# Branch A's third quarter ahead of V, V scaled and mixed by halves, and early loads gated, in a hybrid decoder block on eight cores

## The chip, the cores and the metric

The kernel runs on all 8 cores of one Trainium2 chip. Each core computes 64 of the 512 tokens from its own copy of the weights, with no exchange between cores. The metric is the time in microseconds (us) of the slowest core, as the device measures it.

## What is computed

The reference is one decoder block with two mixers side by side and a convolutional FFN behind them, all in float32. Cut to what matters here:

```python
n = rms_norm(h, norm1_w[l])
proj = n @ w_in[l]
z, xbc, dt_raw, uv, gates = jnp.split(proj, [...], axis=-1)
y_a = ssd_branch(z, xbc, dt_raw, ...)            # branch A: Mamba-2 scan, 2048 channels
y_b = sgu_branch(uv + uv_b[l], v_ln_w[l], v_ln_b[l], w_spatial[l], b_spatial[l])
g_a, g_b = jnp.split(jax.nn.sigmoid(gates + b_gate[l]), 2, axis=-1)
p_a = y_a @ w_branch[l, :SSD_D_INNER]
p_b = y_b @ w_branch[l, SSD_D_INNER:]
h = h + (g_a * p_a + g_b * p_b) @ w_out[l]
n = rms_norm(h, norm2_w[l])
up = causal_dwconv(n @ w_up[l], conv_f_w[l], conv_f_b[l])
a_up, v_up = jnp.split(up, 2, axis=-1)
h = h + (jax.nn.silu(a_up) * v_up) @ w_down[l]
return rms_norm(h, final_norm_w)
```

`sgu_branch` is u * (W v + b): u and v are gelu of two halves of uv, v is layer-normed over its 1024 columns, and W mixes positions within a chunk, one lower-triangular 128x128 matrix for each of 8 column groups.

## The kernel before

**Units.** All large weights are cut into 85 units of 128 x 2048 float32 (1 MB). `ORDER` (line 54) names them in the order in which both SyncE loads them and TensorE uses them: B and C, then for each of four groups j the gate z and the input X of the scan, between them u (the SGU's u), gb and ga (the gates), then pa (branch A's output projection, `pa{c}{q}`: column half c, quarter q of the 2048 channels), V (the SGU's v, two column halves c of two units each), pb, wo, up and down. The units lie in a ring of 15 SBUF slots (`raw`, `LOADS = 15`). SyncE (lines 317 to 348) issues the load of unit u once unit u - 15 is used, which TensorE tells by the semaphore `units_done`; `HELD` makes the loads for units X11 to z21 and X21 to z31 wait for the last of each stretch, so that they come in two bursts.

**Two kinds of units.** B, X and V are wide: they are split on the fly into a high and a low part (ScalarE line 422, VectorE line 610) and multiplied over 512 columns in three products (lines 1008 to 1010 for B and X, 1216 to 1223 for V). All others are narrow: `window` (line 1031) issues 32 matmuls of 66 columns for a unit, straight from `raw`; the trace shows each of these float32 matmuls as two, so a unit is x64 there. Each has a weight load of its own.

**The stretch that is changed.** After X31, the last X unit, TensorE runs pa00, the scan of group 2, pa10, pa01, pa11, then V00, V01, V10, V11 with the decay rows, transposes and scan of group 3 between them, then pa02, `spatial_rows(0)`, pa12, `spatial_rows(1)`, pa03, mix0, mix1, pa13, the sum of squares ysq, and pb00. `branch_a(c, q)` waits for `ys_ready` of q + 1, the scan output of group q, which VectorE finishes at line 786 and keeps in `ys[q % 3]`.

**V on the other engines.** `v_rows(c)` takes a column half of V out of PSUM (VectorE 826 to 830, ScalarE 561 and 564, with the GELU); `v_stats(c)` takes its statistics. After V11 VectorE computes ul = u * ln_w (line 851, two products), the second statistics, mean and variance; GpSimd takes the root; then line 860 scales va (128 rows) and vb (64 rows) over all 1024 columns, each adding one to `v_ready`. Then VectorE reads the results of `spatial_rows(c)` (PSUM jobs r0, r1; line 865), builds qu in six steps, gates pa0 (line 801), and gates the mixes (873, 875), which gives `yb_ready` for pb.

**PSUM jobs.** `JOBS` lists small PSUM results in order: ..., r0, r1, mix0, mix1, ysq, yrow, ... They take two banks in turn: `job()` waits until the job two places earlier has been read (`aux_free`). mix0 so takes the bank of r0, and mix1 that of r1.

Of the kernel before, what the change touches and what calls it, by code (L numbers as in the profile page):

```python
# [8 lines left out]
ALU = mybir.AluOpType  # L9
# [4 lines left out]
W = 512  # L14
# [34 lines left out]
C_LNW, C_LNB = C_SKIP + 16, C_SKIP + 24  # L49
# [3 lines left out]
FG = KF // 2  # L53
ORDER = ["B0", "B1", "C0", "C1", "z00", "z01", "X00", "X01", "u00", "u01", "u10", "u11", "z10", "z11", "X10", "X11",
# [3 lines left out]
for _i in range(2, FG):  # L58
    ORDER += [f"up{_i}:0", f"up{_i}:1", f"down{_i - 2}"]
# [1 line left out]
U = {name: n for n, name in enumerate(ORDER)}  # L61
NU = len(ORDER)
SPLIT = ["B0", "B1"] + [f"X{j}{half}" for j in range(NG) for half in range(2)] + ["V00", "V01", "V10", "V11"]


BURSTS = [("X11", "z21"), ("X21", "z31")]
# [40 lines left out]
def build_program(nc):  # L107
# [16 lines left out]
    with ExitStack() as ctx:  # L124
# [30 lines left out]
        rsy = sb("rsy", [P, 8])  # L155
# [161 lines left out]
        @block.sync  # L317
        def _(sp_eng):
            sp_eng.dma_start(par[:, :], chan).then_inc(par_in, 16)
            for u in range(NU):  # L320
                if u >= LOADS:
                    sp_eng.wait_ge(units_done, HELD.get(u - LOADS, u - LOADS) + 1)
                if u < 2:
                    for i, part in enumerate(QUARTERS):
                        k = 4 * u + i
                        sp_eng.dma_start(loaded_unit(u)[:, part], units[u, :, part]).then_inc(quarter_in[k], 16)
                        sp_eng.dma_start(xk(k), x_cols[:, k, :]).then_inc(x_in[k], 16)  # L327
                elif u >= HALVED:
                    sp_eng.dma_start(loaded_unit(u)[:, FIRST], units[u, :, FIRST]).then_inc(quarter_in[u - HALVED], 16)
                    sp_eng.dma_start(loaded_unit(u)[:, SECOND], units[u, :, SECOND]).then_inc(loaded[u % LOADS], 16)  # L330
                else:
                    sp_eng.dma_start(loaded_unit(u), units[u]).then_inc(loaded[u % LOADS], 16)
                if u == 0:
                    sp_eng.dma_start(wdt, w_dt).then_inc(wdt_in, 16)
                if u == 1:
                    sp_eng.dma_start(valid[:, :], valid_in).then_inc(small_in, 16)
                    sp_eng.dma_start(flat(heads), heads_in.rearrange("a n -> (a n)")
                                     .partition_broadcast(P)).then_inc(small_in, 16)
                if u == U["B1"] + LOADS:
                    sp_eng.dma_start(v_bias[:, :], bias_in.partition_broadcast(P)).then_inc(bias_in_place, 16)  # L340
                if u == U["V11"] + LOADS:
                    sp_eng.dma_start(xt.rearrange("p g t -> p (g t)"), x_win).then_inc(xt_in, 16)
                if u == U["pb00"] + LOADS:
                    wait_bank(sp_eng, f"off{NG - 1}")
                    sp_eng.dma_start(fnw, final_in.partition_broadcast(OWN)).then_inc(fnw_in, 16)
            for c in range(2):
                sp_eng.wait_ge(final[c], 1)
            sp_eng.dma_start(out, down).then_inc(stored, 16)
            sp_eng.wait_ge(stored, 16)
# [249 lines left out]
        def _(dve):  # L599
# [247 lines left out]
            lo_to(8 * NG + 24)  # L847
            v_stats(0)
            v_rows(1)
            for c in range(2):  # L850
                k = st.mark(V.tensor_tensor(half(ul, c), half(ut, c), cols(C_LNW + 4 * c), ALU.mult))
            st.wait(v_stats(1))
            for i, (v, n) in enumerate(two_tiles):
                st.link(V.bn_aggr(bna[0:n, i, :], bns[0:n, i, :, :].rearrange("p a b -> p (a b)")))
# [1 line left out]
            V.tensor_scalar(msy[0:64, 2:3], bna[0:64, 1, 1:2], 1.0, LN_EPS, ALU.mult, ALU.add).then_inc(msq_ready, 1)  # L856
            add_y_square(NG - 1)
            dve.wait_ge(rst_ready, 2)
            for i, (v, n) in enumerate(two_tiles):
                V.tensor_scalar(v[0:n, :], v[0:n, :], bna[0:n, i, 0:1], rsy[0:n, 1 + i:2 + i], ALU.subtract,  # L860
                                ALU.mult).then_inc(v_ready, 1)
            dve.wait_ge(late_in, 48)
            for c in range(2):
                wait_bank(dve, f"r{c}")
# [93 lines left out]
        def _(pe):  # L958
# [239 lines left out]
            branch_a(1, 0)  # L1198
            branch_a(0, 1)
            branch_a(1, 1)  # L1200

            def v_unit(c, half, between=lambda kk: None):

# [36 lines left out]
                MM(b[:, 0:BLOCK4], ones[0:64, :], side(sp2), start=False, stop=True).then_inc(aux_ready, 1)  # L1240

            v_unit(1, 1)
            branch_a(0, 2)
            spatial_rows(0)
            branch_a(1, 2)
            spatial_rows(1)
            branch_a(0, 3)

            def mix(c):
                b = job(f"mix{c}")  # L1250
                pe.wait_ge(v_ready, 2)
                for i, (v, s) in enumerate(((va, sp), (vb, sp2))):
                    for g in range(4):
                        for t in range(2):
                            at_d = (4 * c + g) * P + t * 64
                            ins = MM(b[t * 64:(t + 1) * 64, g * ROWS:(g + 1) * ROWS], v[:, at_d:at_d + 64],
                                     s[:, 4 * c + g, :], start=g == 0 and i == 0, stop=g == 3 and i == 1)
                ins.then_inc(aux_ready, 1)

            mix(0)  # L1260
            mix(1)
            branch_a(1, 3)

            def square_sums(name, src, n):
                b = job(name)
# [155 lines left out]
```

## Time and profile before

| | us |
|---|---|
| median of 2 runs | 389.19 (387.96 to 390.42) |
| the profiled execution, its own time | 393.65 |
| span of its slowest core, core 4 | 391.6 |
| spans of the other cores | 381.3 to 387.4 |
| TensorE busy on core 4 | 350.2 |

All rows below are of core 4 of that one execution unless they say otherwise. Times count from the first instruction of the span. "issue" is idle time that no semaphore in the profile explains. A matmul's end is modelled, so busy time on TensorE says that it had work, not that it ran at its peak.

### The profile page before, as it was taken

Reading aid. Unit: us, or ns where it says so; the run is one execution under the profiler, and the core shown is the slowest. Engines: PE = TensorE matmul, PEld = TensorE weight load, DVE = VectorE, ACT = ScalarE, POOL = GpSimd, SP = SyncE. Lnnn points to the kernel's source line nnn. Section 1 sums busy time; section 2 is a strip of 40 time slices with the busy share of each in tenths; the row PEclk is TensorE's granted clock in tenths of the full one; section 3 lists DMA queues with packets and bytes.
Section 4 is the critical chain, followed back from the end, with each engine's and each line's share of the span. In section 5 each row is a group of like instructions: output and inputs, shape, how many; then the busy total and the mean of one; then the engine's idle time right before and its main releaser. Section 6 shows DMA issues by size and latency. Waiting matters only on the chain.

```text
span 391.6 us, 11238 instructions; the slowest of 8 cores (381.3 to 391.6 us)
## 1 busy us (share of the span) xinstructions
PE 350.2 (89%) x5098; PEld 296.2 (76%) x5098; DVE 185.2 (47%) x368; ACT 122.7 (31%) x214; POOL 25.7 (7%) x44
## 2 busy tenths in 40 slices
PE   4999799999999999999999799997954699789891
PEld 4776788886988998889988787787954687666870
DVE  2585929174012771239424878792201064224353
ACT  3742527346621453115821545310000020000003
POOL 1021002012000100001000100100000010000000
PEclk9899878888888888888889989997989969898998
DMA  7999999998923007980299977887899979999201
GB/s 160 251 322 340 327 326 331 372 319 273 312 95 107 3 3 229 331 300 4 97 295 332 346 219 271 232 259 274 196 316 337 301 247 317 336 342 380 103 3 27
DMA packets 15983, 94.30 MB, mean 241 GB/s; under 512 B 2048, under 2 KB 2304, under 8 KB 5568
## 3 DMA queue, kind: packets, MB, share of 16 engines
q1 hardware_dynamic: 15568, 92.92, 72.7%
q10 hardware_dynamic: 368, 0.68, 0.8%
q8 instruction: 40, 0.66, 0.7%
q14 instruction: 7, 0.06, 0.0%
HBM read 93.32 MB, written 0.26 MB: 239 GB/s over the span
## 4 chain that ended last, share of the span: by engine, by line
PE 84%; issue 8%; DMA 2%; SPq 2%; ACT 1%; DVE 1%; POOLq 0%; POOL 0%; DVEq 0%
PE narrow L1031 34%; PE wide L1008 9%; PE wide L1009 9%; PE wide L1010 9%; PE wide L1321 4%; PE aux L1140 2%; DMA cwin<-w_dt 2%; PE aux L1155 2%; PE aux L1120 1%; PE wide L1216 1%; PE wide L988 1%; PE wide L986 1%; PE wide L987 1%; PE aux L1094 1%; SPq L327 1%
## 5 line engine op out<-in xcount | busy, mean ns | idle before, releaser
L1031 PE MATMUL narrow<-late,raw 128*64 128x66 f32 x1920 | 68.7, 237 | 20.6 <-issue 19.7
L1031 PEld LDWEIGHTS narrow<-late,raw 128*64 128x64 f32 x1920 | 67.3, 151 | 25.5 <-issue 24.3
L610 DVE TENSOR_TENSOR wlo<-raw,whi 128x512 fp32r<-128x512 f32 x56 | 39.4, 711 | 72.2 <-ACT whi L422 72.2
L1008 PE MATMUL wide<-t,whi 128*128 128x512 f32 x144 | 63.8, 443 | 3.1 <-DVE t L628 3.1
L1009 PE MATMUL wide<-t,whi 128*128 128x512 f32 x144 | 61.0, 424 | 0.0
L1010 PE MATMUL wide<-t,wlo 128*128 128x512 f32 x144 | 60.8, 422 | 0.0
L422 ACT ACTIVATE whi<-raw 128x512 fp32r<-128x512 f32 x56 | 34.6, 627 | 76.0 <-PE wide L1010 57.6
L1031 PEld LDWEIGHTS narrow<-nwin,raw 128*64 128x64 f32 x1408 | 49.6, 156 | 6.9 <-issue 6.8
L1031 PE MATMUL narrow<-nwin,raw 128*64 128x66 f32 (+1 forms) x1408 | 51.7, 243 | 2.0 <-issue 2.0
L669 DVE SCALAR_TENSOR_TENSOR xs<-wide,par,xs 128x511 f32<-128x511 f32 (+2 forms) x60 | 40.1, 743 | 0.0
L1008 PEld LDWEIGHTS wide<-t,whi 128*128 128x128 f32 x144 | 30.4, 211 | 10.5 <-issue 4.7
L1010 PEld LDWEIGHTS wide<-t,wlo 128*128 128x128 f32 x144 | 30.4, 211 | 6.4
L1009 PEld LDWEIGHTS wide<-t,whi 128*128 128x128 f32 x144 | 30.6, 212 | 5.6 <-issue 0.2
L922 DVE TENSOR_TENSOR seg<-narrow,late 128x264 f32<-128x264 f32 x11 | 4.8, 432 | 43.2 <-PE narrow L1031 35.7
L1321 PE MATMUL wide<-raw,seg 128*64 128x512 f32 x88 | 24.0, 632 | 0.3 <-POOL seg L403 0.3
L1031 PE MATMUL narrow<-ys,raw 128*64 128x66 f32 x512 | 19.3, 242 | 4.4 <-issue 4.4
L1031 PEld LDWEIGHTS narrow<-ys,raw 128*64 128x64 f32 x512 | 18.2, 156 | 6.0 <-issue 5.9
L585 ACT ACTIVATE xs<-xs 128x128 f32<-128x128 f32 x11 | 3.4, 310 | 61.2 <-DVE xs L937 61.2
L765 DVE TENSOR_TENSOR xw<-aux,wgt 128x512 f32<-128x512 f32 x12 | 8.3, 692 | 20.8 <-PE aux L1140 20.8
L435 ACT ACTIVATE xs<-wide,par 128x512 f32<-128x512 f32 x20 | 13.9, 777 | 10.7 <-DVE wide L657 10.7
L441 ACT ACTIVATE xs<-xs 128x512 f32<-128x512 f32 x20 | 11.5, 622 | 8.2 <-DVE xs L669 8.1
L576 ACT ACTIVATE late<-late 128x264 f32<-128x264 f32 x2 | 0.8, 424 | 41.4 <-DVE late L903 41.4
(196 smaller groups left out, 376.9 us busy)
## 6 DMA issues: line engine op xcount, KB each, us to landing
raw<-units SPq DMA_DIRECT2D x81, 1024.0 KB, 12.5
raw<-units SPq DMA_DIRECT2D x8, 256.0 KB, 7.8
raw<-units SPq DMA_DIRECT2D x4, 512.0 KB, 12.8
seg<-x_cols SPq DMA_DIRECT2D x4, 256.0 KB, 8.8
xw<-x_cols SPq DMA_DIRECT2D x3, 256.0 KB, 7.3
v_bias<-biases SPq DMA_DIRECT2D x1, 512.0 KB, 32.0
xs<-spatial ACTq DMA_DIRECT2D x1, 264.0 KB, 3.9
xs<-spatial_b ACTq DMA_DIRECT2D x1, 264.0 KB, 5.3
```

The lines of the kernel that those rows point to most:

```text
L422: A(high(q), loaded_unit(u)[:, QUARTERS[kk]], ACT.Copy).then_inc(hi_ready, 1)
L435: A(xs[:, f, :], wide[:, f, :], ACT.Identity, bias=col(C_CAB + tile + f), scale=col(C_CAW + 72 + tile + f)).then_inc(first_tap, 1)
L441: A(xs[:, f, :], xs[:, f, :], ACT.Silu).then_inc(silu_ready, 1)
L610: V.tensor_tensor(low_unit(u)[:, part], loaded_unit(u)[:, part], high(q).bitcast(F32), ALU.subtract).then_inc(lo_ready, 1)
L669: ins = V.scalar_tensor_tensor(xs[:, f, back:S], wide[:, f, 0:S - back], col(C_CAW + 24 * (3 - back) + tile + f), xs[:, f, back:S], ALU.mu ...
L765: V.tensor_tensor(by_head(xw[:, t, :] if t < PT else xwin[:, :]), by_head(bank(f"xt{j}{t}")), per_head(w, P), ALU.mult).then_inc(free_bank ...
L1008: MM(wide[:, f, :], high(q)[:, cut], th(k, 0, S), start=first, stop=False)
L1009: MM(wide[:, f, :], high(q)[:, cut], tl(k, 0, S), start=False, stop=False)
L1010: ins = MM(wide[:, f, :], wl, th(k, 0, S), start=False, stop=last)
L1031: ins = MM(o[t * 64:(t + 1) * 64, f * n:(f + 1) * n], weights(u, kk, f * P + t * 64, f * P + (t + 1) * 64), rows(kk), start=first and kk = ...
L1140: ins = turn(b[:, f * P:(f + 1) * P], xs[:, f, t * P:(t + 1) * P], ident[:, :])
L1321: ins = MM(wide[kk * OWN:(kk + 1) * OWN, c, :], fdn[:, 2 * d + kk, :], weights(u, 2 * c + kk, 0, W), start=d == 0, stop=last)
```

## The change

Five edits in one:

- `ORDER`: pa02 and pa12 stand ahead of V00 instead of behind V11, in the loads and in the slots; `branch_a(0, 2)` and `branch_a(1, 2)` move to there on TensorE.
- SyncE waits ahead of the load of u00, the ninth unit, until z01 is used. Until now it issued the first 15 loads with no wait.
- VectorE scales V by column halves: four instructions of 512 columns, each adding one to `v_ready`. `mix(c)` waits for 2c + 2 of them.
- The two ul products come behind the scaling instead of ahead of the second statistics.
- `branch_a(1, 3)` stands between mix0 and mix1 instead of behind both.

```diff
-         "X30", "X31", "pa00", "pa10", "pa01", "pa11", "V00", "V01", "V10", "V11", "pa02", "pa12", "pa03", "pa13",
+         "X30", "X31", "pa00", "pa10", "pa01", "pa11", "pa02", "pa12", "V00", "V01", "V10", "V11", "pa03", "pa13",
...
                     sp_eng.wait_ge(units_done, HELD.get(u - LOADS, u - LOADS) + 1)
+                elif u == U["u00"]:
+                    sp_eng.wait_ge(units_done, U["z01"] + 1)
...
             v_rows(1)
-            for c in range(2):
-                k = st.mark(V.tensor_tensor(half(ul, c), half(ut, c), cols(C_LNW + 4 * c), ALU.mult))
             st.wait(v_stats(1))
...
             dve.wait_ge(rst_ready, 2)
-            for i, (v, n) in enumerate(two_tiles):
-                V.tensor_scalar(v[0:n, :], v[0:n, :], bna[0:n, i, 0:1], rsy[0:n, 1 + i:2 + i], ALU.subtract,
-                                ALU.mult).then_inc(v_ready, 1)
+            for c in range(2):
+                cut = slice(c * W, (c + 1) * W)
+                for i, (v, n) in enumerate(two_tiles):
+                    V.tensor_scalar(v[0:n, cut], v[0:n, cut], bna[0:n, i, 0:1], rsy[0:n, 1 + i:2 + i], ALU.subtract,
+                                    ALU.mult).then_inc(v_ready, 1)
+            for c in range(2):
+                V.tensor_tensor(half(ul, c), half(ut, c), cols(C_LNW + 4 * c), ALU.mult)
...
             branch_a(1, 1)
+            branch_a(0, 2)
+            branch_a(1, 2)
...
             v_unit(1, 1)
-            branch_a(0, 2)
             spatial_rows(0)
-            branch_a(1, 2)
             spatial_rows(1)
             branch_a(0, 3)
...
-                pe.wait_ge(v_ready, 2)
+                pe.wait_ge(v_ready, 2 * c + 2)
...
             mix(0)
+            branch_a(1, 3)
             mix(1)
-            branch_a(1, 3)
```

On TensorE, behind V11 and up to ysq, before (narrow<-ys are pa units, aux<-xs,ones the spatial rows, aux<-xs,seg the mixes, aux<-ones,sqacc is ysq; a matmul of these stands twice in the trace):

```order
L1221 MATMUL wide<-whi,vboth 128x512
L1031 MATMUL narrow<-ys,raw10 64x66 x32
L1239 MATMUL aux<-xs,ones 128x264
L1240 MATMUL aux<-xs,ones 128x264
L1031 MATMUL narrow<-ys,raw11 64x66 x32
L1239 MATMUL aux<-xs,ones 128x264
L1240 MATMUL aux<-xs,ones 128x264
L1031 MATMUL narrow<-ys,raw12 64x66 x32
L1256 MATMUL aux<-xs,seg 64x66 x32
L1031 MATMUL narrow<-ys,raw13 64x66 x32
```

and the same place now, with what each row waits for:

```order
L1228 MATMUL wide<-whi,vboth 128x512
L1246 MATMUL aux<-xs,ones 128x264 [waits sp_ready,aux_free1]
L1247 MATMUL aux<-xs,ones 128x264
L1246 MATMUL aux<-xs,ones 128x264 [waits sp_ready,aux_free0]
L1247 MATMUL aux<-xs,ones 128x264
L1036 MATMUL narrow<-ys,raw12 64x66 [waits loaded12,ys_ready]
L1036 MATMUL narrow<-ys,raw12 64x66 x31
L1261 MATMUL aux<-xs,seg 64x66 [waits v_ready,aux_free1]
L1261 MATMUL aux<-xs,seg 64x66 x15
L1036 MATMUL narrow<-ys,raw13 64x66 [waits loaded13,ys_ready]
L1036 MATMUL narrow<-ys,raw13 64x66 x31
L1261 MATMUL aux<-xs,seg 64x66 [waits v_ready,aux_free0]
```

Of the three pa units between V11 and the first mix one is left, the last pa unit has come between the mixes, and each mix waits for `v_ready` and for the bank of its spatial row.

On VectorE, from the second statistics to the first reading of r0 (late<-aux,par), before:

```order
L830 SCALAR_TENSOR_TENSOR seg<-seg,rst,v_bias 64x512 [waits dve_steps]
L851 TENSOR_TENSOR late<-ut,par 128x264 x2
L838 BN_STATS bns<-seg 128x6 [waits wide_free2]
L838 BN_STATS bns<-seg 64x6 [waits wide_free3]
...
L793 TENSOR_TENSOR sqacc<-sqacc,decay 128x264 [waits sq_added,y_sq]
L860 TENSOR_SCALAR seg<-seg,bna,rsy 128x1024 [waits rst_ready]
L860 TENSOR_SCALAR seg<-seg,bna,rsy 64x1024
L865 TENSOR_TENSOR late<-aux,par 128x264 [waits aux_ready,late_in]
```

and now:

```order
L833 SCALAR_TENSOR_TENSOR seg<-seg,rst,v_bias 64x512 [waits dve_steps]
L841 BN_STATS bns<-seg 128x6 [waits wide_free2]
L841 BN_STATS bns<-seg 64x6 [waits wide_free3]
...
L863 TENSOR_SCALAR seg<-seg,bna,rsy 128x512 [waits rst_ready]
L863 TENSOR_SCALAR seg<-seg,bna,rsy 64x512
L863 TENSOR_SCALAR seg<-seg,bna,rsy 128x512
L863 TENSOR_SCALAR seg<-seg,bna,rsy 64x512
L866 TENSOR_TENSOR late<-ut,par 128x264 x2
L870 TENSOR_TENSOR late<-aux,par 128x264 [waits aux_ready,late_in]
```

The two ul products have moved from ahead of the statistics to between the scaling and the reading of r0, and the scaling has become four instructions.

## Rows read from the trace of the kernel before

**Rows 1.** The page's TensorE line, and TensorE's waits: us, times, longest.
```profile
PE 350.2 (89%) x5098; PEld 296.2 (76%) x5098; DVE 185.2 (47%) x368; ACT 122.7 (31%) x214; POOL 25.7 (7%) x44
...
PE narrow L1031 <- issue: 26.2, 11, 4.9
```

**Rows 2.** DMA queues: packets, MB, share of the 16 engines.
```profile
q1 hardware_dynamic: 15568, 92.92, 72.7%
...
q8 instruction: 40, 0.66, 0.7%
```

**Rows 3.** Stages: length, PE, PEld, DVE, ACT, POOL busy, clock, DMA share, GB/s.
```profile
44.00:49.20 5.20, 3.17 (x56) 3.04 (x56) 5.20 (x9) 0.99 (x2) 0.00 (x0) 0.64 0.99 328
...
179.60:190.50 10.90, 10.90 (x321) 10.82 (x317) 9.01 (x16) 6.79 (x15) 1.22 (x1) 0.81 0.01 3
...
268.30:271.80 3.50, 3.47 (x50) 3.33 (x52) 0.43 (x1) 0.00 (x0) 0.00 (x0) 0.50 0.56 229
...
281.50:366.00 84.50, 64.45 (x1469) 55.27 (x1464) 24.32 (x65) 4.83 (x12) 4.43 (x9) 0.90 0.95 315
366.00:382.00 16.00, 15.26 (x310) 11.84 (x310) 7.88 (x21) 0.93 (x3) 1.37 (x3) 1.00 0.01 4
```

**Rows 4.** The chain in z01: start, length, what.
```profile
44.00 2.03 issue
46.03 3.13 PE narrow L1031 x54
```

**Rows 5.** The chain in pa10 to pa11: core 4, then the end of core 6's.
```profile
221.02 0.70 PE narrow L1031 x24
221.72 1.97 issue
223.68 6.72 PE narrow L1031 x168
...
225.95 1.44 PE narrow L1031 x41
```

**Rows 6.** Timeline of VectorE, ys of group 2: core 4, then core 6.
```profile
230.45 0.43 DVE L786 TENSOR_TENSOR ys<-zs,par 128x264 f32<-128x264 f32 x1
...
228.19 0.43 DVE L786 TENSOR_TENSOR ys<-zs,par 128x264 f32<-128x264 f32 x1
```

**Rows 7.** The chain from the end of V11 to the wo units.
```profile
254.07 2.02 PE narrow L1031 x64
256.09 0.64 PE aux L1239 x2
...
262.69 2.32 PE aux L1256 x64
...
265.86 2.48 issue
268.33 2.47 PE narrow L1031 x40
...
271.80 5.45 PE narrow L1031 x128
...
283.71 4.89 issue
288.60 5.55 PE narrow L1031 x127
294.16 2.50 issue
```

**Rows 8.** Timeline of ScalarE and VectorE between V11 and the reading of r0.
```profile
256.26 0.63 ACT L564 ACTIVATE seg<-seg 64x512 f32<-64x512 f32 x1 [0.73 <-DVE seg L830]
...
256.15 0.76 DVE L851 TENSOR_TENSOR late<-ut,par 128x264 f32<-128x264 f32 x2
...
258.62 0.15 DVE L855 TENSOR_SCALAR msy<-bna 128x1 f32<-128x1 f32 x1
...
259.93 1.53 DVE L860 TENSOR_SCALAR seg<-seg,bna,rsy 128x1024 f32<-128x1024 f32 x2 [0.60 <-POOL rsy L356]
261.38 0.42 DVE L865 TENSOR_TENSOR late<-aux,par 128x264 f32<-128x264 f32 x1
```

## Prediction

> **What bounds the kernel now.** I read the page's first lines, then the waits of TensorE, the DMA queues, the stages one by one, and last the chain of waits around the places that the change touches. TensorE is busy for 350.2 of 391.6 us and the chain that ended last runs along it, so what counts is what TensorE does and waits for. Its largest wait is one that no semaphore explains: 26.2 us in 11 pieces, always ahead of the narrow matmuls of line 1031 [rows 1]. Three things say what it is. The instruction queue q8 moved 0.66 MB in 40 transfers, 16.5 KB each [rows 2]. After the piece at 283.71 us come 127 matmuls (each with its weight load) and then the next piece, at 294.16 us [rows 7]: a fixed number of instructions lies between two pieces. And the pieces come only where weights stream: none at 179.6 to 190.5 us, where 321 narrow matmuls run without a gap and the DMA engines are 1% busy, but many at 281.5 to 366 us, where they are 95% busy and TensorE works for only 64.45 of 84.5 us [rows 3]. So I read these pieces as TensorE having run out of instructions, because the next block queues behind megabytes of weights.
>
> The Trainium skill ("Runtime: NRT & Kernel Launch", Instruction fetch mechanics) gives blocks of 16 KiB or 256 instructions, fetched ahead, and calls the cost of crossing a block mostly hidden. The size agrees with the 16.5 KB; that it is hidden does not agree with 26.2 us. By its rule the change could return nothing of these pieces; that is rival D.
>
> A second effect follows long idle: after 2.48 us of it the granted clock is 0.50 (the lower level) for 268.3 to 271.8 us [rows 3, 7].
>
> **The load gate.** Loads from u00 on wait until z01 is done, 44.00 + 2.03 + 3.13 = 49.16 us in this trace [rows 4]. Behind the waiting load on SyncE stand all later ones and the bias of V; x, the first eight units and the small inputs are ahead of it. The DMA engines, 99% busy at 328 GB/s at 44 to 49.2 us [rows 3], then run dry early, and the block TensorE waited 2.03 us for should come sooner. Bounds: from nothing (X01 is still streaming) to all of 2.03 us plus half-clock work behind it; I take -1.0. What is late next: a unit of 1 MB at 328 GB/s needs 3.2 us, so u00 lands near 53 us, long before its use at 81 us, and the last gap in the loads of the middle (DMA 1% busy at 179.6) absorbs the rest. But the narrow work of u and z1 now meets fuller queues; one crossing there may cost up to 1 us. I take +0.3.
>
> **The third quarter ahead of V.** No work is added: two units at 2.02 us each (64 matmuls in the trace) move ahead of V's first matmul, and their slots come free some 20 us earlier. They need ys of the third group. VectorE ends it at 230.45 + 0.43 = 230.88 us, TensorE now ends pa11 at 223.68 + 6.72 = 230.40: a wait of 0.5 us. That is luck of this core: its pa10 lost 1.97 us to a fetch. On core 6 pa11 ends at 227.39 and ys at 228.19 + 0.43 = 228.62: 1.2 us [rows 5, 6]. The block fetched at the end of pa11 is also wanted sooner, as 128 narrow matmuls now follow instead of V's slow ones. Bounds: 0.5 us, and 3.8 us, which is the wait if TensorE reached the end of pa11 without loss (221.02 + 3 x 2.02 = 227.1). I take +1.5. V itself stays fed: its high and low parts are made in the same order.
>
> **V's rows by halves, and mix between.** Before, from the end of V11 (254.07) to mix0 (262.69) three branch units and two spatial pairs fill 8.62 us. Afterwards one branch unit and the two pairs are left: 2.02 + 4 x 0.64 = 4.6 us. What is mix0 waiting for then? Scaling starts 259.93 - 254.07 = 5.9 us after V11. Leaving out the two ul products (0.76 us) saves only 0.5, since the second statistics wait for ScalarE's GELU, ended 256.26 + 0.63 = 256.89: so 5.4. Two full scalings take 1.45 us to the next start; a scaling of half the columns costs between half (0.4) and, with the 0.15 us of a one-column instruction as its fixed part, 0.48. The first halves would be there at about 5.4 + 0.9 = 6.3 us. But mix0 has a second condition: its PSUM bank is r0's, and VectorE reads r0 only behind all four half scalings and now also the ul products: 5.4 + 1.7 + 0.7 + 0.4 = 8.2 us [rows 8]. So the halves don't help; mix0 waits 8.2 - 4.6 = 3.6 us. Bounds: 1.6 us (the scalings alone) and 3.9. I take +3.6. pa13 then covers mix1, and yb for pb00 is ready some 9 steps of 0.42 us after the ul products, at 5.4 + 1.7 + 0.7 + 3.8 = 11.6, against 8.2 + 1.16 + 2.02 + 1.16 = 12.5 and ysq on top on TensorE: no wait.
>
> **What goes.** The 2.48 us at 265.86: that block is now asked for ahead of the 3.6 us of waiting, and is there. -2.5, between 0 (it comes elsewhere) and 2.5. The half clock behind it cost 2.47 us for 40 matmuls that take 1.26, and 5.45 for 128 that take 4.04: 2.6 us [rows 7]. The new wait should bring 3.4 us of half clock itself, some 1.7 us lost. Net -0.9, between -2.6 and 0.
>
> **The tail.** From 281.5 us it lives on blocks fetched past a full queue: 4.89 and 2.50 us at its start [rows 7]. Two slots are freed earlier and the pause ahead of mix0 lets the queue drain, so the first pieces should shrink. Bounds: 0, and 6 us if the first two all but vanish with their half clock. I take -1.5, nearer to nothing, as the queue stays 95% busy.
>
> **The sum** on the profiled execution (393.65 us, span 391.6, so 2.1 lie around it): -1.0 + 0.3 + 1.5 + 3.6 - 2.5 - 0.9 - 1.5 = -0.5, giving 393.2. It was 4.5 above the median of 389.19, and I put the same sum on the median: 388.7 us.
>
> **Rivals.**
> A. The tail relaxes far more: fetches of the whole FFN meet a shorter queue. For it: 84.5 us hold only 64.45 of work, and at 366 to 382 us, where the DMA engines rest, TensorE is busy for 15.26 of 16. Against it: the bytes of the tail are the same and saturate the queue. Price: -6 instead of -1.5 and -2 for the gate: 388.7 - 4.5 - 1 = 383, and 380 with half clock saved too.
> B. The halves work as meant: r0's bank is free in time and mix0 waits 1.6 us, too short for the half clock. For it: the wait names the halves. Against it: the order of VectorE's own instructions. 388.7 - 2.0 - 1.7 = 385.
> C. Slower: ys starves TensorE ahead of V. Price 3.8 instead of 1.5 us, with half clock over the moved units (2.02 to 3.6 each, as in 268.3 to 271.8): 388.7 + 2.3 + 1.7 + a fetch of 1.5 just behind = 394. It decides from the point where pa10 and pa11 lose less than about 1 us to fetches. Against it: all but a few narrow stretches under load do lose.
> D. The issue pieces are not bound to the queue (or simply move): gate, -2.5, -0.9 and tail all give nothing: 389.2 + 1.5 + 3.6 = 394.3. Against it: rows 3.
>
> **How the numbers follow.** Forecast (385.5 to 392) 0.50, A 0.17, B 0.10, C 0.13, D 0.10. A measurement of this kernel can tell about 2% from no change, 7.8 us: under 381.4 or over 397. Faster: a little over half of A and a trace of B, 0.11. Slower: the ends of C and D, 0.05. Within: 0.84. The range that keeps 8 in 10 is 382 to 395, cutting the better end of A and the worse of C and D.
>
> **What would show it.** SyncE's first wait for TensorE at u00, DMA idle for some us ahead of 49; the piece at 44 us shortened; a wait for DVE ys ahead of pa02 of 0.5 to 2 us; V's stage of 23.6 us unchanged; an idle of about 3.6 us ahead of mix0, ended by VectorE's reading of r0 rather than by the scaling; no issue piece between mix0 and pb00; smaller pieces at wo. I am wrong if mix0 waits under 2 us (B), if the pieces between V11 and pb11 remain (D), or if the tail from wo to the last unit shortens by more than 4 us (A).

## The result, and the profile after

| | us |
|---|---|
| before, median of 10 executions | 391.0 (387.96 to 394.16) |
| changed, median of 11 executions | 382.76 (376.44 to 387.65) |
| changed / before | 0.968, 95% interval 0.962 to 0.974 |
| the profiled execution, its own time | 376.44 |
| span of its slowest core, core 0 | 374.4 |
| spans of the other cores | 366.9 to 373.4 |

The change makes the kernel 3.2% faster. The forecast was no change. In some executions the cores of one die or of both show a lower granted clock and the time is longer; the two medians hold all executions (382.76 / 391.0 is 0.979), the ratio only those without that. Of the changed kernel's cores, over these executions, 18 of 96 had a mean granted clock under 0.915; in the profiled one, the fastest of all, none had. The head of the page after, with the clock line of its 40 slices:

```profile
span 374.4 us, 11240 instructions; the slowest of 8 cores (366.9 to 374.4 us)
...
PE 327.9 (88%) x5098; PEld 274.9 (73%) x5098; DVE 185.2 (49%) x370; ACT 122.6 (33%) x214; POOL 25.3 (7%) x44
...
PEclk9999999979999999999999999998989999898997
```

The page of the kernel before has, in the same place, this line:

```profile
PEclk9899878888888888888889989997989969898998
```

TensorE has the same 5098 matmuls and is busy for 327.9 us where it was 350.2 [rows 1]. Waits do not count as busy, so what went here is not waits: the same work took less time. The clock lines say why: the 8s (with one 7) from the fifth slice to the twenty-first have become 9s (with one 7). The stretches show it in numbers. Columns are those of [rows 3]; first core 0 of the changed kernel:

```profile
38.00:44.00 6.00, 6.00 (x203) 6.00 (x204) 6.00 (x11) 5.97 (x10) 0.00 (x0) 1.00 0.32 130
44.00:49.20 5.20, 5.20 (x80) 4.59 (x76) 5.20 (x10) 1.11 (x2) 0.00 (x0) 1.00 0.14 46
...
68.00:75.00 7.00, 2.32 (x11) 1.85 (x10) 1.39 (x2) 2.59 (x4) 0.00 (x0) 0.88 1.00 341
75.00:80.00 5.00, 5.00 (x14) 3.94 (x14) 0.95 (x2) 1.26 (x4) 0.00 (x0) 0.50 1.00 378
...
160.00:200.00 40.00, 40.00 (x589) 34.93 (x587) 22.25 (x37) 18.25 (x33) 1.22 (x1) 1.00 0.66 232
```

and core 0 of the kernel before:

```profile
38.00:44.00 6.00, 5.42 (x180) 5.28 (x176) 6.00 (x11) 5.97 (x10) 0.00 (x0) 0.99 1.00 332
44.00:49.20 5.20, 4.00 (x64) 3.70 (x65) 5.20 (x9) 0.51 (x2) 0.00 (x0) 0.81 1.02 339
...
160.00:200.00 40.00, 40.00 (x563) 35.54 (x562) 19.88 (x34) 17.02 (x31) 1.21 (x1) 0.81 0.55 181
```

Before, the granted clock fell to 0.81 near 44 us and came back near 203 us, on every core of that profile. After, it is 1.00 from 38 to 200 us on core 0 except at 68 to 80 us, where it falls to 0.50 behind a wait. TensorE works without a gap at 160 to 200 us in both; only the speed differs. The price is in the busy time of one matmul, at 80 to 200 us (busy time over the count; the mean ns of one is longer, as neighbouring matmuls overlap). Before:

```profile
L1031 PE MATMUL narrow<-nwin,raw 128*64 128x66 f32 x1130 | 41.5, 243 | 0.0
L1008 PE MATMUL wide<-t,whi 128*128 128x512 f32 x78 | 35.1, 450 | 0.0
L1009 PE MATMUL wide<-t,whi 128*128 128x512 f32 x78 | 33.8, 433 | 0.0
L1010 PE MATMUL wide<-t,wlo 128*128 128x512 f32 x77 | 33.4, 433 | 0.0
```

and after:

```profile
L1013 PE MATMUL wide<-t,whi 128*128 128x512 f32 x95 | 38.6, 406 | 0.0
L1015 PE MATMUL wide<-t,wlo 128*128 128x512 f32 x96 | 37.7, 393 | 0.0
L1014 PE MATMUL wide<-t,whi 128*128 128x512 f32 x96 | 37.7, 393 | 0.0
L1036 PE MATMUL narrow<-nwin,raw 128*64 128x66 f32 x1152 | 36.7, 223 | 0.2 <-issue 0.2
```

The 287 wide ones of after, 114.0 us, would take 102.3 / 233 x 287 = 126.0 at the price of before; the 1152 narrow ones, 36.7 us, would take 41.5 / 1130 x 1152 = 42.3. That is 12.0 + 5.6 = 17.6 us, an estimate of what the clock gave for the work between 80 and 200 us; what it gave from 44 to 80 us is not in it. Against it stand waits that were not there before. TensorE's waits after (us, times, longest):

```profile
PE narrow L1036 <- issue: 21.4, 12, 3.6
PE aux L1099 <- ACT bc L491: 4.7, 1, 4.7
PE aux L1261 <- DVE late L870: 4.0, 1, 4.0
...
PE narrow L1036 <- DVE ys L789: 0.4, 1, 0.4
```

The pieces without a releaser went from 26.2 [rows 1] to 21.4 us, but on the other cores they were 20.1 to 28.4 before and are 19.0 to 23.3 now, so that this is little more than the difference between cores. The lines of 4.7 and 4.0 us are new. The chain of waits says who stands behind it, and what happened in z01 [rows 4] and from pa02 to the wo units [rows 7]:

```profile
38.01 7.81 PE narrow L1036 x256
...
50.12 22.19 DMA raw<-units
...
72.93 0.38 ACT bc L491
73.35 1.98 PE aux L1099 x8
...
215.32 2.78 PE narrow L1036 x86
218.10 1.86 issue
219.96 1.50 PE narrow L1036 x42
...
253.48 0.35 DVE late L870
253.88 1.92 PE aux L1261 x32
...
270.74 3.35 issue
```

C0 to z01, four units, run through in 7.81 us with no gap. The loads held back until then put X10's weights at 72.3 us. ScalarE's next instruction in its own order is the high part of X10, and the small copy `bc` that TensorE wants comes behind it. The timeline of ScalarE there:

```profile
72.39 0.63 ACT L425 ACTIVATE whi<-raw 128x512 fp32r<-128x512 f32 x1 [11.11 <-DMA raw<-units]
72.93 0.37 ACT L491 ACTIVATE bc<-aux 128x264 f32<-128x264 f32 x1
```

ScalarE stood for 11.11 us on a transfer, and TensorE for 4.7 us on ScalarE (2.1 to 5.8 us on the eight cores).

For comparing kernels I use three marks that lie in every trace: the end of ys of group 2 on VectorE [rows 6], the first matmul of mix0, and the end of the span. The table has the median over the eight cores of each profiled execution (medians of differences, so they need not add up):

| us | ys of group 2 | from ys to mix0 | from mix0 to the end |
|---|---|---|---|
| before | 229.2 | 30.8 | 126.5 |
| changed | 212.8 | 38.0 | 120.6 |
| changed_3 | 215.3 | 37.8 | 122.0 |
| gate_only_2 (the gate alone) | 214.6 | 32.1 | 124.0 |
| no_gate (all but the gate) | 229.5 | 37.3 | 123.1 |
| gate_order | 212.8 | 36.4 | 120.9 |
| r_early | 213.8 | 35.8 | 120.6 |
| x10_first | 206.6 | 32.5 | 123.3 |

The first column, made ahead of everything that the other four edits touch, gives 16.4 us, more than the whole gain. Behind it the changed kernel loses 7.2 us up to mix0 and wins 5.9 back after it.

### The profile page after: what moved, and what is told of

It is laid out like the page before. It is cut to its first block, busy times and chain, and to the rows that moved or that the text cites. A ratio compares the mean times of both kernels' runs of the same rounds, so it can differ in the third digit from the quotient of the medians.

```text
span 374.4 us, 11240 instructions; the slowest of 8 cores (366.9 to 374.4 us)
## 1 busy us (share of the span) xinstructions
PE 327.9 (88%) x5098; PEld 274.9 (73%) x5098; DVE 185.2 (49%) x370; ACT 122.6 (33%) x214; POOL 25.3 (7%) x44
## 4 chain that ended last, share of the span: by engine, by line
PE 70%; DMA 8%; issue 8%; DVE 7%; SPq 3%; ACT 3%; POOL 0%; ACTq 0%; POOLq 0%; DVEq 0%
PE narrow L1036 30%; PE wide L1013 8%; PE wide L1015 8%; PE wide L1014 8%; DMA raw<-units 6%; PE wide L1326 4%; DMA cwin<-w_dt 2%; DVE xs L672 2%; PE aux L1145 2%; SPq L335 1%; PE aux L1125 1%; PE aux L1261 1%; PE wide L1223 1%; PE aux L1099 1%; PE aux L1160 1%
## 5 line engine op out<-in xcount | busy, mean ns | idle before, releaser
L1036 PE MATMUL narrow<-late,raw 128*64 128x66 f32 x1920 | 66.8, 232 | 17.0 <-issue 16.0
L1036 PEld LDWEIGHTS narrow<-late,raw 128*64 128x64 f32 x1920 | 65.1, 146 | 22.0 <-issue 20.8
L1013 PE MATMUL wide<-t,whi 128*128 128x512 f32 x144 | 60.5, 420 | 2.9 <-DVE t L631 2.9
L1015 PE MATMUL wide<-t,wlo 128*128 128x512 f32 x144 | 57.7, 400 | 0.0
L1014 PE MATMUL wide<-t,whi 128*128 128x512 f32 x144 | 57.6, 400 | 0.0
L1036 PEld LDWEIGHTS narrow<-nwin,raw 128*64 128x64 f32 x1408 | 42.6, 137 | 4.3 <-issue 4.3
L1036 PE MATMUL narrow<-nwin,raw 128*64 128x66 f32 (+1 forms) x1408 | 44.6, 223 | 0.2 <-issue 0.2
L1013 PEld LDWEIGHTS wide<-t,whi 128*128 128x128 f32 x144 | 28.0, 194 | 10.2 <-issue 4.7
L1015 PEld LDWEIGHTS wide<-t,wlo 128*128 128x128 f32 x144 | 27.9, 194 | 6.4
L1014 PEld LDWEIGHTS wide<-t,whi 128*128 128x128 f32 x144 | 28.1, 195 | 5.5 <-issue 0.2
L1036 PE MATMUL narrow<-ys,raw 128*64 128x66 f32 x512 | 17.7, 230 | 5.7 <-issue 5.3
L1326 PEld LDWEIGHTS wide<-raw,seg 128*64 128x64 f32 x88 | 8.2, 145 | 7.3 <-issue 6.1
```

The source lines that it names most:

```text
L1013: MM(wide[:, f, :], high(q)[:, cut], th(k, 0, S), start=first, stop=False)
L1014: MM(wide[:, f, :], high(q)[:, cut], tl(k, 0, S), start=False, stop=False)
L1015: ins = MM(wide[:, f, :], wl, th(k, 0, S), start=False, stop=last)
L1036: ins = MM(o[t * 64:(t + 1) * 64, f * n:(f + 1) * n], weights(u, kk, f * P + t * 64, f * P + (t + 1) * 64), rows(kk), start=first and kk = ...
L1326: ins = MM(wide[kk * OWN:(kk + 1) * OWN, c, :], fdn[:, 2 * d + kk, :], weights(u, 2 * c + kk, 0, W), start=d == 0, stop=last)
```

## Experiments

Times are medians of this kernel's executions, with the extremes. The ratio compares with the kernel before, run on the same chip, with its 95% interval. "Low cores" counts cores whose mean granted clock over the span was under 0.915, out of all cores of all executions; in the first batch the kernel before had 42 of 56. The count says that a core was slow on average; in which stretch, only the one traced execution of each kernel shows.

### First batch: is it the gate, and is it the idle time in z01?

After the result one theory was that the idle of TensorE in z01 (2 us at 44 us, right where the clock fell) sets off the low clock, and that the gate helps by taking it away. The rival was that the streaming loads do it.

**gate_only**: the kernel before with the gate alone.

```diff
                     sp_eng.wait_ge(units_done, HELD.get(u - LOADS, u - LOADS) + 1)
+                elif u == U["u00"]:
+                    sp_eng.wait_ge(units_done, U["z01"] + 1)
```

> The kernel before plus the load gate alone (loads from u00 on wait for z01). Theory G (the gate is what made the changed kernel faster, through TensorE's granted clock from z01 to X31, 0.81 before and 1.00 after): ratio to before 0.965 to 0.98, granted clock 0.93 or more on most cores, no issue piece in z01, X31 used near 201 us instead of 216. Rival O (the order around V and the halves gave it): ratio 0.995 or more, clock near 0.89.

Measured: 376.41 us (375.57 to 385.19), ratio 0.967 (0.962 to 0.972), 2 of 32 low cores.

**no_gate**: the changed kernel without these two lines.

> The changed kernel without the load gate; the order around V, the halves and mix stay. Theory G: ratio to before 0.99 to 1.01, clock near 0.89 on all cores, the 2 us issue piece in z01 back. Rival O: ratio 0.965 to 0.98.

Measured: 395.38 us (394.1 to 399.39), ratio 1.021 (1.011 to 1.031), 34 of 40 low cores. The gate makes the gain. The rest of the change costs 1 to 3% here, at the low clock, which is more than was expected (part of it may be that more of its cores were low); and not all cores fell. Its profile holds a contrast within one execution (cores 0 to 3 had 0.862 to 0.895):

```profile
core 4: 389.5 us, clock 0.887
core 5: 391.1 us, clock 0.889
core 6: 367.3 us, clock 0.965
core 7: 371.9 us, clock 0.962
```

Cores 6 and 7 kept the full clock, on the same die as 4 and 5, and were some 20 us faster with the same program. The chain of core 6 around z01:

```profile
43.36 1.85 issue
45.21 1.85 PE narrow L1034 x54
```

It had the idle time, with the DMA engines 100% busy at 44 to 60 us, and a clock of 1.00 there and at 60 to 200 us. Idle is not enough.

**gate_c1**: the changed kernel with the gate opened after C1, two units earlier.

```diff
-                    sp_eng.wait_ge(units_done, U["z01"] + 1)
+                    sp_eng.wait_ge(units_done, U["C1"] + 1)
```

> The changed kernel with the gate opened earlier: loads from u00 on wait for C1 (used near 42 us) instead of z01 (46 us), so that the DMA engines hardly pause, while the block of instructions asked for at 40 us still meets a nearly empty queue. Theory I (the idle of TensorE in z01 sets off the low granted clock): no idle in z01, clock 0.93 or more, and 1 to 4 us faster than the changed kernel, since ScalarE's wait for X10 near 68 us shrinks by 3.7 us: ratio 0.955 to 0.97. Theory L (streaming loads beside narrow matmuls there set it off, idle or not): clock near 0.89, ratio 0.98 to 1.0.

Measured: 375.05 us (373.81 to 378.36), ratio 0.964 (0.956 to 0.973), 2 of 32 low cores. Beside changed_3 on the same chip (380.25, below) it is 5.2 us faster, more than expected. The wait for `bc` shrank to at most 1.9 us on every core: it comes from how late X10 is asked for.

**gate_idle**: the changed kernel, and TensorE waits for a small extra load ahead of z01, so that it stands idle there as before, but with the large loads still held.

```diff
...
                 elif u == U["u00"]:
+                    sp_eng.wait_ge(units_done, U["z00"] + 1)
+                    sp_eng.dma_start(spare[:, :], valid_in).then_inc(spare_in, 16)
                     sp_eng.wait_ge(units_done, U["z01"] + 1)
...
             project("z0", 0)
+            pe.wait_ge(spare_in, 16)
             project("z0", 1)
```

> The changed kernel with an idle of TensorE put in by hand ahead of z01: it waits for a small load that SyncE issues when z00 is used, about 2 us, while the weight queue is empty. Theory I: clock near 0.89, ratio 0.99 to 1.0. Theory L: clock stays 0.93 or more, ratio 0.97 to 0.975, the price of the idle alone (2 us, 0.5%) on top of the changed kernel.

Measured: 382.49 us (381.57 to 385.49), ratio 0.985 (0.977 to 0.992), 2 of 32 low cores. On the slowest core TensorE stood for 1.55 us there:

```profile
43.45 0.02 issue
43.46 1.55 DMA spare<-valid
```

The mean clocks of all cores in the profile stayed at 0.955 to 0.970. The theory that idle time alone sets off the low clock falls. Beside the changed kernel on the same chip (changed_3, 380.25) it is 2.2 us slower, about the idle time put in.

### Second batch: idle together with streaming loads?

On another chip; the kernel before ran at 392.73 us (389.21 to 396.53) with 124 of 136 low cores. The theory left was that idle time and streaming loads must come together.

**c1_idle**: gate_c1 with the idle time of gate_idle, the loads streaming by then.

```diff
...
-                    sp_eng.wait_ge(units_done, U["z01"] + 1)
+                    sp_eng.wait_ge(units_done, U["C1"] + 1)
+                elif u == U["u01"]:
+                    sp_eng.wait_ge(units_done, U["z00"] + 1)
+                    sp_eng.dma_start(spare[:, :], valid_in).then_inc(spare_in, 16)
...
             project("z0", 0)
+            pe.wait_ge(spare_in, 16)
```

> The changed kernel with the gate opened at C1 and an idle of TensorE ahead of z01 while weights stream: SyncE issues u00 when C1 is used, then a small load when z00 is used and all other loads right behind it; TensorE waits for the small load, some 2 to 3 us. Theory B (it takes an idle of TensorE and streaming loads together near 43 us): clock near 0.89 on most cores, ratio 0.99 to 1.01. Theory S (what matters is the pause in the loads or the length of the queue before 43 us, TensorE's idle plays no part): clock 0.95, ratio 0.965 to 0.975.

Measured: 388.11 us (379.11 to 399.66), ratio 0.970 (0.959 to 0.981), 8 of 40 low cores. In the profile TensorE of core 7 stood for 4.53 us at 44.5 us with the DMA engines at 87% (44 to 50 us), and the mean clocks of all cores were 0.952 to 0.974. Core 7 behind it:

```profile
60.00:200.00 140.00, 138.70 (x1791) 118.62 (x1790) 71.54 (x130) 67.55 (x119) 9.75 (x11) 1.00 0.74 244
```

**fill**: the kernel before, no gate, and two matmuls between z00 and z01 whose results nothing uses, so that TensorE has work where it stood.

```diff
             project("z0", 0)
+            for _ in range(2):
+                MM(aux[:, 1, :], ones[:, :], diag[:, :], start=True, stop=True)
             project("z0", 1)
```

> The kernel before, no gate, with two matmuls of 512 columns into an unused bank between z00 and z01 (2.2 us, results not used), so that TensorE works where it had run out of instructions; loads stream as before. Theory B: no idle in z01, clock 0.93 or more, ratio 0.965 to 0.98. Theory S: clock near 0.89, ratio 0.995 to 1.01.

Measured: 395.85 us (393.93 to 397.29), ratio 1.007 (1.001 to 1.013), 76 of 80 low cores. No idle, and the low clock all the same, on core 2:

```profile
44.00:50.00 6.00, 6.00 (x88) 4.25 (x85) 6.00 (x10) 1.57 (x3) 0.00 (x0) 0.81 0.99 340
60.00:200.00 140.00, 139.21 (x1704) 120.18 (x1703) 64.66 (x118) 62.27 (x111) 9.75 (x11) 0.81 0.58 194
```

So idle in z01 is neither needed nor enough, with loads or without. In this profile cores 0 to 5 also had 0.79 to 0.81 over 300 to 380 us, while cores 6 and 7 had 0.98 there.

**c1_only**: the kernel before with the gate at C1 alone.

> The kernel before plus the gate opened at C1 and nothing else. Theory G: ratio 0.955 to 0.965, faster than the changed kernel on the same chip by 1 to 2%, as the other parts of the change cost 3 to 6 us (wait ahead of mix0 4.0 us, wait for the block in pa12) and the gate at z01 makes ScalarE wait for X10. Rival P (the other parts are worth something once the clock is high): 0.97 or more, slower than the changed kernel.

Measured: 389.94 us (386.21 to 390.25), ratio 0.989 (0.980 to 0.997), 38 of 48 low cores. That is a miss: 0.955 to 0.965 was expected. In its profile (core 4) the loads pause while z00 runs and come back during z01, and the clock falls nevertheless:

```profile
38.00:44.00 6.00, 6.00 (x188) 5.47 (x182) 6.00 (x11) 5.60 (x9) 0.00 (x0) 1.00 0.05 18
44.00:50.00 6.00, 6.00 (x98) 5.43 (x95) 6.00 (x11) 1.70 (x3) 0.00 (x0) 0.85 0.80 240
...
60.00:200.00 140.00, 139.21 (x1703) 120.31 (x1702) 62.47 (x106) 60.38 (x109) 9.33 (x11) 0.81 0.65 218
```

c1_idle, on this chip, had 8 of 40 low cores with the same gate for u00. It differs from c1_only in three things: TensorE's idle, the loads behind u00 held until z00 is used, and the other four edits. Which of them kept its cores up is not shown; that the idle time did is possible.

**changed_again**: the changed kernel.

> The changed kernel itself on this chip, to compare with: ratio 0.965 to 0.975, clock 0.95 on the fast runs.

Measured: 390.45 us (377.86 to 401.57), spread over 24 us, so that no ratio is given, 14 of 48 low cores against 124 of 136 before. That the gate keeps the clock up in most cores holds on this chip too, but not in all.

### Third batch: the wait at 68 us, and a longer pause

On the chip of the first batch; before 390.83 us (387.18 to 393.83), 42 of 88 low cores.

**gate_only_2** is gate_only again.

> The gate alone again (before plus loads from u00 on behind z01), beside the changed kernel on the same chip. If the other parts of the change cost what the trace shows (4.0 us ahead of mix0, some 1 to 2 us in pa12), it is 3 to 6 us faster than the changed kernel: ratio 0.96 to 0.975 where executions keep the full clock. Rival P (the other parts pay for themselves): no faster than the changed kernel.

Measured: 376.38 us (375.23 to 377.69), ratio 0.961 (0.955 to 0.967), 0 of 48 low cores.

**changed_3** is the changed kernel again.

> The changed kernel on the same chip as gate_only_2. Theory G with costs elsewhere: 3 to 6 us slower than gate_only_2. Rival P: as fast or faster.

Measured: 380.25 us (379.35 to 384.62), ratio 0.971 (0.966 to 0.975), 2 of 48 low cores. Beside gate_only_2, with 2 and 0 of 48 low cores, the other four edits cost 3.9 us.

**x10_first**: the kernel before, gated at z01, with X10 loaded ahead of the other units behind the gate.

```diff
-            for u in range(NU):
+            first, x10 = U["u00"], U["X10"]
+            for u in [*range(first), x10, *(v for v in range(first, NU) if v != x10)]:
...
+                elif u == x10:
+                    sp_eng.wait_ge(units_done, U["z01"] + 1)
```

> Before plus the gate at z01, with X10 loaded first when it opens. X10 then lands near 53 us instead of 72, so ScalarE's stop there and TensorE's wait of 3 to 6 us near 68 us with the half clock behind it go: 4 to 7 us faster than gate_only_2, ratio 0.95 to 0.965. If the clock at 68 us has another cause, the wait goes but the half clock stays, and it is 3 us.

Measured: 369.78 us (368.55 to 371.0), ratio 0.944 (0.939 to 0.949), 0 of 48 low cores. It beats both kernels, and gate_only_2 by 6.6 us. The wait for `bc` is gone on every core and the clock is 1.00 through its place (core 5, the slowest). So that wait, with the half clock behind it, is not what keeps the clock up:

```profile
68.00:75.00 7.00, 7.00 (x87) 6.25 (x87) 2.17 (x4) 1.54 (x3) 0.00 (x0) 1.00 1.03 349
```

**x10_long**: the same, but the gate opens only at X00, a pause of some 15 us.

```diff
-                    sp_eng.wait_ge(units_done, U["z01"] + 1)
+                    sp_eng.wait_ge(units_done, U["X00"] + 1)
```

> As x10_first, but the gate opens only when X00 is used, near 57 us: a pause in the loads of some 15 us instead of 5. Theory S (the pause in the loads beside the narrow matmuls keeps the granted clock up, and a short one does so only in some executions): fewer executions near 390 us than x10_first, a narrower spread, same best time. Theory R (the limiter is entered by chance, whatever the loads do): same share of slow executions as x10_first.

Measured: 385.44 us (373.54 to 387.44), ratio 0.956 (0.943 to 0.969), 10 of 48 low cores. A longer pause does not keep more cores up: more fell, not fewer. Its profile is of an execution without low cores, so where the others fell is not shown. The longer pause also moves the full queue to 120 to 130 us: there the DMA engines of the slowest core are 97% busy and its TensorE works for 7.69 of 10 us, where x10_first has 10.00 on every core with the DMA engines at 2 to 11%.

### Fourth batch: the parts behind X31, and C1 again

On a third chip; before 392.49 us (389.35 to 402.81), 74 of 88 low cores.

**c1_only_2** is c1_only again.

> Before plus the gate opened at C1, beside gate_only_3 on one chip. Theory Q (a shorter queue up to 42 us is enough): as many cores at the high clock as gate_only_3, ratio 0.955 to 0.965. Theory S (the stream must pause while z01 runs): more cores near 0.89 than gate_only_3, ratio 0.975 to 0.99.

Measured: 371.27 us (368.32 to 383.58), ratio 0.942 (0.931 to 0.952), 2 of 48 low cores. The same program had 38 of 48 low cores in the second batch, on another chip. Here its core 0 has the full clock with the DMA engines at 102% right behind the pause:

```profile
44.00:50.00 6.00, 6.00 (x47) 5.04 (x42) 5.93 (x12) 1.72 (x4) 0.00 (x0) 1.00 1.02 313
```

**gate_only_3** is gate_only again.

> Before plus the gate at z01, third time: ratio 0.96 to 0.97 and nearly all cores above 0.93 in clock, whichever chip it is. If the limiter differs by chip, several cores near 0.89 and a ratio of 0.97 to 0.99.

Measured: 377.4 us (373.49 to 400.58), ratio 0.955 (0.945 to 0.965), 8 of 48 low cores.

**gate_order**: gate_only with pa02 and pa12 ahead of V, in `ORDER` and on TensorE; nothing of the halves.

```diff
...
+            branch_a(0, 2)
+            branch_a(1, 2)
...
-            branch_a(0, 2)
             spatial_rows(0)
-            branch_a(1, 2)
             spatial_rows(1)
```

> The gate plus pa02 and pa12 ahead of V, without the halves, the moved ul products and the split mix. If the order costs by the block fetched in pa12, it is 1 to 2 us slower than gate_only_3; mix0 then comes 4.6 us after V11 and waits for the scaling, ready 7.5 us after V11: a wait of about 3 us, shown as a wait for DVE seg or late. So in all 2 to 4 us slower than gate_only_3, ratio 0.965 to 0.975, and the changed kernel's loss is then that of the order.

Measured: 383.37 us (378.2 to 394.69), ratio 0.966 (0.955 to 0.977), 7 of 48 low cores. The medians of gate_order and gate_only_3 lie 6.0 us apart, but both hold executions with low cores. The executions without any have 378.2 and 378.32 us here, and 373.49, 375.64 and 375.89 there: the move of pa02 and pa12 costs about 2.6 us, inside the 2 to 4 expected. TensorE's waits in it name two prices; the first stands on every core, the second is the slowest core's and 0 to 0.6 us on the others:

```profile
PE aux L1258 <- DVE late L867: 3.4, 1, 3.4
...
PE narrow L1033 <- DVE ys L788: 1.8, 1, 1.8
```

**r_early**: the changed kernel, with VectorE reading r0 and r1 ahead of the scaling of V.

```diff
             add_y_square(NG - 1)
+            dve.wait_ge(late_in, 48)
+            for c in range(2):
+                wait_bank(dve, f"r{c}")
+                V.tensor_tensor(half(qu, c), bank4(f"r{c}"), cols(C_LNB + 4 * c), ALU.mult).then_inc(free_bank(f"r{c}"), 1)
             dve.wait_ge(rst_ready, 2)
...
-            dve.wait_ge(late_in, 48)
             for c in range(2):
-                wait_bank(dve, f"r{c}")
-                V.tensor_tensor(half(qu, c), bank4(f"r{c}"), cols(C_LNB + 4 * c), ALU.mult).then_inc(free_bank(f"r{c}"), 1)
```

> The changed kernel with r0 and r1 read ahead of the scaling of V, so that mix0's bank is free in time. TensorE's wait ahead of mix0 falls from 4.0 us to about 2 us (the scaling of the first halves, some 6.3 to 6.8 us after V11) and names the scaling; 1 to 3 us faster than the changed kernel's 380.25 where the clock stays up. Rival: the wait stays at 4.0, so the bank was not what held it.

Measured: 376.19 us (374.26 to 376.34), ratio 0.957 (0.951 to 0.963), 0 of 48 low cores. TensorE's wait ahead of mix0:

```profile
PE aux L1262 <- DVE seg L867: 2.1, 1, 2.1
```

It falls from 4.0 to 2.1 us, on every core, and is now released by the scaling of V. So the bank of r0 held mix0, not V. With the bank free the halves do what they say: on core 0 the four half scalings run from 248.75 to 250.66 us and mix0 starts at 249.89. The clock still fell to 0.50 behind this wait, from 251.5 to 254.5 us on that core. The changed kernel itself did not run on this chip, so its time is not compared. Beside gate_only_3 (375.64, the middle one of its executions without low cores) the other four edits with the bank free cost 0.6 us, where they cost 3.9 in the third batch, on another chip: most of their cost seems to be the bank, though no run compares the two on one chip.

## Why the prediction was wrong

The prediction gave -0.5 us in all; measured is -8.2 (391.0 to 382.76, medians of all executions). That 382.76 lies inside the wide range of 382 to 395 and next to rival A's 383 is luck: neither was argued from what happened. The step that failed is **the load gate**, priced at -1.0 for the stall in z01 and +0.3 for what is late next, with nothing for the clock of the work behind it.

- **The clock was no term of the sum.** [rows 3] showed 0.64 at 44 to 49.2 us and 0.81 at 179.6 to 190.5. The first I took for the half clock behind the idle time, a bound of the gate's term, and the second got no price. A line of windows over the whole span would have shown one stretch of 160 us at 0.81 that begins in the very unit the gate touches. It was worth 17.6 us for the work between 80 and 200 us alone (12.0 + 5.6, above), more than all terms that I did price. That the gate would end it could hardly have been read from the trace of before. That a stretch of this size ran at less than the full clock could, and the range should have allowed for it. gate_only (0.967) against no_gate (1.021) shows that the gate alone makes it.
- **"What is late next" looked at TensorE's units only.** u00 came in time, as I had written. X10 came at 72.3 us, and it was ScalarE that wanted it first, ahead of the copy that TensorE needed: 4.7 us of wait and the clock at 0.50 behind it (75 to 80 us), against the +0.3 I took. x10_first gives that back: 6.6 us beside gate_only_2.
- **The stall in z01** (-1.0, bounds 0 to -2.03): gone altogether, 7.81 us for 256 matmuls without a gap; the mechanism was right.
- **The third quarter ahead of V** (+1.5): the wait for ys was 0.4 us on core 0 (0 to 1.4 on the others) and the piece in pa12 1.86. Together 2.3, inside the bounds.
- **V's rows by halves** (+3.6, released by the reading of r0): 4.0 us, released by line 870, which is that reading. r_early shows the bank as cause. Mechanism and size were right; rival B fell for the reason given against it. From ys to mix0 the table has 32.1 us for the gate alone and 37.8 for changed_3 (37.3 for no_gate, 38.0 in the first profile), so +5.7 for the two parts together, forecast as 1.5 + 3.6 = 5.1.
- **What goes** (-2.5 and -0.9) **and the tail** (-1.5): this is where the sum of the order part went off. From mix0 to the end the table has 126.5 us before and 124.0 with the gate alone; changed_3 has 122.0, the first profile 120.6. So the order returned 2.0 to 3.4 us, not 4.9, and without the gate also 3.4 (no_gate, 123.1). The piece of 2.48 us between the mixes and pb00 was read from one core: on the eight cores of before it is 0.83 to 2.65 us. It is gone on all eight in the changed kernel, as forecast. With the gate alone it is still there, 1.47 to 2.75 us long. On the slowest core no half clock comes behind it, as it did before [rows 7]:

```profile
248.62 0.85 PE narrow L1033 x24
249.47 1.62 issue
251.10 1.39 PE narrow L1033 x40
```

 That is the slowest core of gate_only_2: 40 matmuls in 1.39 us instead of 2.47. How the missing 1.5 us or more divide between the pieces and the tail is not shown. The new wait ahead of mix0 brings half clock of its own, as forecast. On core 0 of the changed kernel mix0 and pa13 take 1.92 + 2.92 us instead of 1.16 + 2.02, which is 1.7 us lost, the forecast's figure; the clock is 0.71 for 253 to 256 us:

```profile
253.00:256.00 3.00, 2.12 (x37) 1.88 (x39) 2.86 (x8) 0.00 (x0) 0.00 (x0) 0.71 0.44 180
```

 Four edits that I had summed to about nothing (+1.5 + 3.6 - 2.5 - 0.9 - 1.5 = +0.2) cost 3.9 us (changed_3 less gate_only_2).

Rival A had the right sign and the wrong mechanism: its 383 us came from the tail, and the tail from wo on was 107.9 us before (391.6 - 283.71) and 103.7 after (374.4 - 270.74). That is 4.2, a little past the point named for A, though on one core each and not the same core. The bulk is not there. Rival D fell where it could be seen: the piece in z01 went when the queue was empty, and the one ahead of pb00 is gone; that 21.4 us of pieces are left shows that most of them only moved or stayed. C's price was not reached.

**What stays open.** That the loads behind z00 and z01 decide the clock of the next 160 us is shown by experiment: one wait on SyncE, with the same matmuls (gate_only against before, no_gate against the changed kernel). How they do is not. Idle time in z01 is excluded as what sets off the low clock (gate_idle, c1_idle, fill, cores 6 and 7 of no_gate). The wait for `bc` near 70 us is excluded as a cause (x10_first). That any pause in the loads there is enough is contradicted by c1_only, and that a longer one is safer by x10_long. That a shorter queue is enough fits c1_only_2, but the same program failed on another chip. Whether TensorE's idle in c1_idle helped is not separated. What two neighbouring cores share that could decide it was not tried.

The Trainium skill ("TensorE: Matmul & The Clock Gate", Part 1) has a level of 13/16 of the 2.4 GHz clock that the whole die is taken to once three of its cores run dense matmuls, and that is held while the load lasts. The level agrees with the 0.81 of the rows. That the whole die goes together does not: in no_gate cores 4 and 5 had 0.81 from 44 us to 200 while 6 and 7, on the same die with the same matmuls, had 1.00. Nor do such matmuls on all cores always bring it: in the profile of the changed kernel all eight cores have 1.00 over 80 to 200 us.

## What to carry to other kernels

Print the granted clock stage by stage before anything else, and treat a long stretch below 1.00 as a term of the sum with a price of its own, even where nothing says how the change would move it. When loads are delayed, look for every engine's first use of each of them, in that engine's own order, not only for TensorE's: moving X10 alone to the front made 376.4 us into 369.8. Read what a gap costs from all cores and not from the slowest alone: the piece that was forecast to return 2.5 us was 0.83 to 2.65 us long, depending on the core. And when an instruction is moved on one engine, look at what else waits behind it: V's halves could not help while the bank of r0 was read behind them.

## What was unexpected of the hardware

- A stretch of 160 us at 0.81 that starts or doesn't, at one point early in the program, depending on when loads are issued. Low cores: 42 of 88 before and 0 of 48 with the gate on one chip, 124 of 136 and 14 of 48 on a second, 74 of 88 and 8 of 48 on a third (the second with the whole change).
- Cores fall in pairs. Of the pairs 0 and 1, 2 and 3, 4 and 5, 6 and 7, over the 150 executions of all kernels whose clocks are on record (600 pairs), 252 were low on both cores and only 1 on one of the two. A die often split: in 71 of 300 cases some of its cores were low and others not. In fill, cores 6 and 7 alone stayed out of the second stretch near 0.81 (mean 0.896 and 0.897, the others 0.830 to 0.839).
- One program (c1_only) had 38 of 48 low cores and 389.94 us in one batch, 2 of 48 and 371.27 us in another on another chip. Each was measured once, so chip and occasion are not told apart; on one and the same chip the kernel before had 42 of 56 in the first batch and 42 of 88 in the third.
